# The first stage of a hybrid decoder step: x blocks and token halves in turn, and a convolution state summed on VectorE

## The chip, the cores and the metric

The kernel runs on one core of one Trainium2 chip. The metric is the device time of one execution in microseconds (us); the median of several runs is compared. One further execution was recorded by the hardware profiler, and all rows below are from it.

## The reference

One step of a decoder layer for two request groups: 512 prompt tokens, and 8 sample requests with one new token each (520 token columns in all), D_MODEL 1024, all float32.

```
xn = RMSNorm(x); q | k | v | glu_in | gates = xn @ w_in
A: three groups of dilated sliding-window attention (8 heads x 64), merged by softmax weights, @ w_attn_out
u = glu_a * sigmoid(glu_b)                       # 1024 channels
B: causal depthwise convolution of u, width 31 -> LayerNorm -> swish -> @ w_conv_out
   prompt: zeros to the left of u; sample: the 30 rows of state_conv to the left of the new u
h = x + (sigmoid(g_A) * A + sigmoid(g_B) * B) @ w_o
y = h + relu(RMSNorm(h) @ w_ff1)^2 @ w_ff2
```

It also returns the new key and value windows and the last 30 rows of u. For a sample token the convolution is the sum over 30 state rows times 30 taps per channel, plus tap 31 times the new u, plus a bias.

## The kernel before

Activations lie with channels on partitions and 520 tokens along the free axis, in two halves of 260 (`HT`). Each product is made from a high part rounded to fp32r and the remainder: x is held as `x_high` and `x_low`, each weight tile of 1024 x 128 as `w_high` and `w_low`. A *unit* (`unit`, L673) is one weight tile against all tokens: 8 k tiles, three products (high-high, high-low, low-high) and two halves, 48 matmuls. For each unit SP loads the raw tile (`load`, L457), ScalarE rounds it (`cast`, L1008), VectorE subtracts (`split`, L1284). There are two slots; a load waits for the split two units back, a cast for the end of the unit that used its slot.

Each engine has its own program, written out in order; semaphores alone tie them together, so a waiting instruction holds everything behind it on its engine. The stages are: the first stage (x is squared, normalised, transposed, split), the GLU stage (16 units; loops of four units, `Fori(0, 4)`), four rounds of q, k, v and gates (`qkv_pair`, `act_pair`, `dve_pair`), and then the convolution, attention and feed-forward products.

In the first stage x comes in five blocks (four of 128 tokens, one of 8). ScalarE squares all five (L1026) with a root after each (L1029), then rounds the transposed blocks from PSUM (L1035). VectorE scales a block (`x_scale`, L1308 to L1312) and takes the low part (`x_part`, L1176). TensorE transposes a block (L704); behind block 1 stand 8 transposes of the channel rows (the convolution taps and four vectors, L710), which wait for five DMAs, and behind block 4 stand 16 transposes of the state rows (L717), which ScalarE copies (L1044). VectorE multiplies the state by the taps and sums it (L1360, L1362) before the first GLU split.

In the GLU stage VectorE does for each four units: a split per unit, the product u after every second unit (L1376), and 8 of the 31 taps for each of the two new channel tiles (`glu_taps`, `tap` L1184): 4 after the first product, 4 in the next unit, 8 after the second product. The other taps follow in `dve_pair`, where the squares of a q or k tile are split (L1238, L1240) for TensorE's sums (L579). Behind GLU three small operations finish the sample tokens' convolution (L1386 to L1390).

On SP the order is: x and the gain row, weights 0 and 1, the channel rows (L473, L475), the state rows in one DMA (L476), weights 2 and 3, and then the loads of the loops. POOL waits for the end of the sample convolution before it starts to load keys (L1604).

Of the kernel before, what the change touches and what calls it, by code (L numbers as in the profile page):

```python
# [46 lines left out]
F32 = mybir.dt.float32  # L47
# [68 lines left out]
def build_step(nc, x_prompt, x_sample, cache_k1, cache_v1, cache_k2, cache_v2, cache_k3, cache_v3,  # L116
# [13 lines left out]
    with ctx:  # L130
# [63 lines left out]
        state_rows, at = place("state_rows", [120, 2, D], F32, at)  # L194
# [23 lines left out]
        state, at = place("state", [P, KT, TS, CW - 1], F32, at)  # L218
        assert at <= 212863 - 64, at
# [71 lines left out]

        def pair(n):

            return ps[:, 2 * n:2 * n + 2, 0:HT]
# [25 lines left out]
        state_in = sem("state_in")  # L320
        qkg_in = sem("qkg_in")
# [14 lines left out]
        state_tr = sem("state_tr")  # L336
        state_done = sem("state_done")
# [112 lines left out]
        def _(sp):  # L450
# [221 lines left out]
        def _(pe):  # L672
            def unit(a, b, it, out, high, low, ready=None, k0=0, first=True, last=True, cols=None, part=None):  # L673
# [10 lines left out]
                for k in (range(nk) if part is None else (part,)):  # L684
# [3 lines left out]
                    for n, (w, x) in enumerate(((wh, high), (wh, low), (wl, high))):  # L688
                        for h in range(2):
# [6 lines left out]
            for i in range(5):  # L696
                n = P if i < NB else TS
                pe.wait_ge(x_scaled, i + 1)
                if i == 3:
                    pe.wait_ge(chan_done, 1)  # L700
                if i == 4:
                    pe.wait_ge(x_low_done, 1)
                for k in range(KT):
                    mm = pe.transpose(ps[:, 2 * (i % 4) + k // 4, (k % 4) * P:(k % 4) * P + n],  # L704
                                      xn_tok[0:n, i % 2, k * P:(k + 1) * P], ident[0:n, 0:n])
                mm.then_inc(x_tr, 1)
                if i == 1:
                    pe.wait_ge(chan_in, 16 * 5)
                    for k in range(KT):
                        mm = pe.transpose(ps[:, 7, k * NCV:(k + 1) * NCV], chan_rows[:, k * P:(k + 1) * P], ident[0:NCV, 0:NCV])  # L710
                    mm.then_inc(chan_tr, 1)

            pe.wait_ge(x_low_done, 4)
            pe.wait_ge(state_in, 16)
            for k in range(KT):
                for h in range(2):
                    mm = pe.transpose(ps[:, 4 + k // 2, (k % 2) * 240 + h * 120:(k % 2) * 240 + (h + 1) * 120],  # L717
                                      state_rows[:, h, k * P:(k + 1) * P], ident[0:120, 0:120])
            mm.then_inc(state_tr, 1)
            pe.wait_ge(x_low_done, 5)  # L720


            with pe.Fori(0, 4) as it:
                for j in range(4):
                    if j == 2:
                        pe.wait_ge(state_done, 1)
                    pe.wait_ge(u_done, at_(j // 2 + 1, 2, it))
                    unit(U_GLU + j, 4, it, pair(j), x_high, x_low).then_inc(unit_done, 1)
            pe.wait_ge(u_done, 7 + 2)
# [277 lines left out]
        def _(act):  # L1007
# [10 lines left out]

            act.wait_ge(consts, 1)
            act.wait_ge(dve_c, 1)  # L1020
            for i in range(5):
# [5 lines left out]
                if i:  # L1027
                    act.wait_ge(x_var, i)
                    act.activation(x_rstd[:, i - 1:i], x_rstd[:, i - 1:i], ACT.Sqrt).then_inc(x_sd, 1)  # L1029
            act.wait_ge(x_var, 5)  # L1030
            act.activation(x_rstd[:, 4:5], x_rstd[:, 4:5], ACT.Sqrt).then_inc(x_sd, 1)
            for i in range(5):
                n = P if i < NB else TS
                act.wait_ge(x_tr, i + 1)
                act.activation(x_high[:, :, i * P:i * P + n],  # L1035
                               ps[:, 2 * (i % 4):2 * (i % 4) + 2, :].rearrange("p h (k c) -> p (h k) c", k=4)[:, :, 0:n],
                               ACT.Copy).then_inc(x_high_done, 1)
                if i == 1:
                    act.wait_ge(chan_tr, 1)
                    act.activation(chan[:, :, :], ps[:, 7, 0:KT * NCV], ACT.Copy).then_inc(chan_done, 1)  # L1040
                if i in (2, 3):
                    cast(i - 2, 0, 0)
            act.wait_ge(state_tr, 1)
            act.activation(state[:, :, :, :].rearrange("p (h k) b r -> p h (k b r)", h=4), ps[:, 4:8, 0:480], ACT.Copy).then_inc(state_done, 1)  # L1044
# [131 lines left out]
        def x_part(dve, i):  # L1176
# [3 lines left out]
            dve.tensor_tensor(x_low[:, :, i * P:i * P + n],  # L1180
                              ps[:, 2 * (i % 4):2 * (i % 4) + 2, :].rearrange("p h (k c) -> p (h k) c", k=4)[:, :, 0:n],
# [19 lines left out]
        def dve_pair(dve, split, tt, t2):  # L1201
# [32 lines left out]
            for i in range(9):  # L1234
                split(U_QKV + PER_T * t2 + i + 2, 2 * PER_T, tt)
                if i < 6:
# [4 lines left out]
                                      ALU.subtract).then_inc(sq_split, 1)  # L1241
                if 1 <= i <= 6:
# [40 lines left out]
        def _(dve):  # L1283
# [31 lines left out]
            x_variance(0)  # L1315
            for i in range(5):
                if i + 1 < 5:
                    x_variance(i + 1)
                dve.wait_ge(x_sd, i + 1)
                dve.reciprocal(x_rinv[:, i:i + 1], x_rstd[:, i:i + 1]).then_inc(x_rs, 1)  # L1320
                if i == 0:
# [437 lines left out]
```

## Time and profile before

| | |
|---|---|
| median of 3 runs | 1051.63 us (1049.58 to 1053.15) |
| the profiled execution | 1053.37 us, span 1051.6 us |
| TensorE matmuls busy | 1008.1 us (96%), x8334 |
| VectorE busy | 602.4 us (57%), x904 |
| ScalarE busy | 434.2 us (41%), x712 |
| POOL busy | 140.9 us (13%) |
| mean granted TensorE clock | 0.990 |

PE is TensorE, PEld its weight loads, DVE VectorE, ACT ScalarE, SPq the queue of SP. "Idle before" is the time the engine stood before an instruction, with what ended it. The granted clock is a share of full speed (2.4 GHz).

### The profile page before, as it was taken

To read this page: it belongs to the slowest core of one execution; us is meant where nothing else is said; L and a number is where in the kernel's file an instruction comes from. 1 tells how busy PE (TensorE), PEld (TensorE's weight loads), DVE (VectorE), ACT (ScalarE), POOL (GpSimd) and SP (SyncE) were. 2 spreads that over 40 slices of the span, in tenths; PEclk is the share of its full clock that TensorE was granted. 3 is DMA by queue.
4 is the path that set the end of the run, shared out by engine and by line. 5 is a ranking of instruction groups with operands and counts; after the bars stand their busy time and mean duration, and the time that the engine had idled before them with its cause. 6 is when DMAs were issued, how large, how long until landed. Compare 5 with 4: busy or idle time off the path is not lost.

```text
span 1051.6 us, 21887 instructions
## 1 busy us (share of the span) xinstructions
PE 1008.1 (96%) x8334; PEld 978.7 (93%) x8334; DVE 602.4 (57%) x904; ACT 434.2 (41%) x712; POOL 140.9 (13%) x211
## 2 busy tenths in 40 slices
PE   2999999999989999999999999999999999999998
PEld 2899999899879989989988989999999999999998
DVE  3677789688668868967744454554432234443221
ACT  4433334644544463465731443354522124542221
POOL 4000010330240033036210031300000000000010
PEclk9999999999989999999999999999999999999999
DMA  6223586778579478656654222543444434344442
GB/s 184 81 82 98 174 268 214 189 244 293 169 178 347 134 195 280 223 132 172 184 163 172 88 66 80 162 149 125 144 139 131 148 122 150 122 147 132 159 140 70
DMA packets 173667, 169.58 MB, mean 161 GB/s; under 512 B 8506, under 2 KB 163418, under 8 KB 170887
## 3 DMA queue, kind: packets, MB, share of 16 engines
q1 hardware_dynamic: 163271, 138.49, 41.6%
q0 software_dynamic: 10320, 30.09, 10.5%
q8 instruction: 47, 0.77, 0.3%
q14 instruction: 29, 0.24, 0.1%
HBM read 159.19 MB, written 64.86 MB: 213 GB/s over the span
## 4 chain that ended last, share of the span: by engine, by line
PE 88%; ACT 3%; issue 2%; DMA 2%; DVE 2%; SPq 1%; POOL 1%; DVEq 0%; ACTq 0%
PE ps L690 79%; PE ps L630 2%; PE ps L617 1%; DMA w_raw<-in_w_in_dram 1%; DMA chan_rows<-in_norm_g_dram 1%; PE ps L579 1%; PE ps L586 1%; ACT w_high L1012 1%; POOL gate_a L1701 1%; PE ps L807 1%; PE ps L604 1%; PE ps L608 1%; PE ps L796 1%; ACT v_tok L929 0%; DVE conv L1195 0%
## 5 line engine op out<-in xcount | busy, mean ns | idle before, releaser
L1287 DVE TENSOR_TENSOR w_low<-w_raw,w_high 128x1024 fp32r<-128x1024 f32 x152 | 188.6, 1241 | 316.0 <-ACT w_high L1012 315.4
L1012 ACT ACTIVATE w_high<-w_raw 128x1024 fp32r<-128x1024 f32 x152 | 161.0, 1059 | 480.6 <-PE ps L690 461.6
L690 PE MATMUL ps<-x_high,w_high 128*128 128x260 f32 x1600 | 329.7, 287 | 7.7 <-issue 4.0
L690 PE MATMUL ps<-x_high,w_low 128*128 128x260 f32 x1600 | 323.7, 284 | 0.0
L690 PE MATMUL ps<-x_low,w_high 128*128 128x260 f32 x1600 | 323.0, 284 | 0.0
L690 PEld LDWEIGHTS ps<-x_high,w_high 128*128 128x128 f32 x1600 | 248.5, 190 | 13.4 <-issue 9.0
L690 PEld LDWEIGHTS ps<-x_high,w_low 128*128 128x128 f32 x1600 | 248.0, 190 | 0.0
L690 PEld LDWEIGHTS ps<-x_low,w_high 128*128 128x128 f32 x1600 | 247.8, 189 | 0.0
L1195 DVE SCALAR_TENSOR_TENSOR conv<-u_in,chan,conv x240 | 167.9, 746 | 9.4 <-DVE conv L1195 7.9
L690 PE MATMUL ps<-hid_high,w_high 128*128 128x260 f32 x512 | 103.7, 284 | 0.0
L690 PE MATMUL ps<-hid_high,w_low 128*128 128x260 f32 x512 | 103.1, 283 | 0.0
L690 PE MATMUL ps<-hid_low,w_high 128*128 128x260 f32 x512 | 103.0, 283 | 0.0
L690 PEld LDWEIGHTS ps<-hid_high,w_high 128*128 128x128 f32 x512 | 78.8, 189 | 0.2
L690 PEld LDWEIGHTS ps<-hid_high,w_low 128*128 128x128 f32 x512 | 78.9, 188 | 0.0
L690 PEld LDWEIGHTS ps<-hid_low,w_high 128*128 128x128 f32 x512 | 78.8, 188 | 0.0
L690 PE MATMUL ps<-c_high,w_high 128*128 128x260 f32 x256 | 53.1, 289 | 1.8 <-DVE gate_a L1488 1.8
L690 PE MATMUL ps<-c_low,w_high 128*128 128x260 f32 x256 | 52.9, 289 | 0.0
L690 PE MATMUL ps<-c_high,w_low 128*128 128x260 f32 x256 | 52.6, 288 | 0.0
L1722 POOL DMA_DIRECT2D out_dram<-y_tok x6 | 4.8, 796 | 350.1 <-ACT ys_tok L1166 350.1
L690 PEld LDWEIGHTS ps<-c_high,w_high 128*128 128x128 f32 x256 | 40.6, 194 | 4.1 <-issue 2.3
L690 PEld LDWEIGHTS ps<-c_high,w_low 128*128 128x128 f32 x256 | 40.7, 194 | 0.0
L690 PEld LDWEIGHTS ps<-c_low,w_high 128*128 128x128 f32 x256 | 40.6, 194 | 0.0
(245 smaller groups left out, 1048.8 us busy)
## 6 DMA issues: line engine op xcount, KB each, us to landing
w_raw<-in_w_in_dram SPq DMA_DIRECT2D x68, 512.0 KB, 4.4
w_raw<-in_w_ff_dram SPq DMA_DIRECT2D x64, 512.0 KB, 4.0
out_dram<-in_cache_v_dram SPq DMA_DIRECT2D x64, 256.0 KB, 7.9
out_dram<-in_cache_k_dram SPq DMA_DIRECT2D x64, 256.0 KB, 4.0
out_dram<-in_cache_k_dram SPq DMA_DIRECT2D x8, 1022.0 KB, 8.8
out_dram<-in_cache_v_dram SPq DMA_DIRECT2D x8, 1022.0 KB, 9.9
k<-in_cache_k_dram POOLq DMA_DIRECT2D x8, 512.0 KB, 9.0
q<-new_qkv POOLq DMA_DIRECT2D x8, 512.0 KB, 7.7
```

Source lines behind the costliest of these rows:

```text
L579: mm = pe.matmul(ps[:, nb, 0:HT], head_ones_r[:, :], part[:, i % 2, h * HT:(h + 1) * HT], start=part is sq_high, stop=part is sq_low)
L586: mm = pe.transpose(ps[:, nb, blk * P:(blk + 1) * P], src[:, blk * P:(blk + 1) * P], ident[:, :])
L604: mm = pe.matmul(ps[:, hh, 2 * P - n:2 * P], qk[hp, 0, here], qk[hp, 3, k0:k0 + n], start=True, stop=True)
L608: mm = pe.matmul(ps[:, hh, (g + 1) * P:(g + 2) * P], qk[hp, g, here], qk[hp, 3 + g, here], start=True, stop=True)
L617: mm = pe.transpose(ps[:, nb, n * P:(n + 1) * P], probs[:, hh, n * P:(n + 1) * P], ident[:, :])
L630: mm = pe.matmul(ps[hp, nb, here], v_tok[:, kb, g, hp], probs_t[:, hh, n * P:(n + 1) * P], start=first, stop=last)
L690: mm = pe.matmul(out[:, h, :], w[:, k, n0:n0 + P], x[:, k0 + k, h * HT:(h + 1) * HT], start=(first and k == 0 and n == 0), stop=(last and ...
L796: mm = pe.matmul(ps[32 * b:32 * (b + 1), 4 + half, :], s_prob_t[0:n, g, 4 * half + b, :], v_tiles[g][0:n, 4 * half + b, :], start=g == 0, ...
L807: mm = pe.matmul(ps[:, 6 + y, :], head_sel[:, j - 1, :], row_w[:, y, :, :].rearrange("p b c -> p (b c)"), start=True, stop=True)
L1012: act.activation(w_high[a % 2][:, :, :], w_raw[a % 2][:, :, :], ACT.Copy).then_inc(cast_done, 1)
L1195: dve.scalar_tensor_tensor(dst, src, w, dst, ALU.mult, ALU.add).then_inc(tap_done, 1)
L1287: dve.tensor_tensor(w_low[a % 2][:, :, :], w_raw[a % 2][:, :, :], w_high[a % 2][:, :, :].bitcast(F32), ALU.subtract).then_inc(split_done, 1)
```

## The change

The state tile, its 16 transposes and its copy go. State rows and taps are loaded as rows of 64 channels, 16 partitions per request; VectorE multiplies and sums them after the second four GLU units, and two matmuls with every second column of the identity bring the sums to channels on partitions in the last four. In the first stage ScalarE and VectorE treat one block after the other; TensorE runs transposes of the identity (`warm`) between the blocks, and the first two units are run by token halves, the first halves before blocks 3 and 4 are transposed. The channel rows are transposed after those. TensorE's first and last GLU rounds are written out. The second four taps of each second tile move into the next unit, the very last into `dve_pair`, whose outer loop is written out. ScalarE loads its tables by hand. SP loads weights 2 and 3 ahead of the state.

```diff
-            sp.dma_start(state_rows[:, :, :], state_conv[0].rearrange("(h b) r c -> (b r) h c", h=2)).then_inc(state_in, 16)
             for u in range(2, 4):
                 load(u, 0, 0, win[:, :, COL_GA + (u % 2) * D + P:COL_GA + (u % 2) * D + 2 * P])
+            for b in range(TS):
+                sp.dma_start(state_rows[b * 16:(b + 1) * 16, :, :], state_conv[0, b].rearrange("r (q e) -> q r e", e=E)).then_inc(state_in, 16)
+                sp.dma_start(tap_rows[b * 16:(b + 1) * 16, :, :], conv_w[0, 0:CW - 1].rearrange("r (q e) -> q r e", e=E)).then_inc(tap_rows_in, 16)
...
+            def x_transposes(i):
                 n = P if i < NB else TS
                 pe.wait_ge(x_scaled, i + 1)
+                if i == NB:
+                    pe.wait_ge(x_low_done, 3)
...
+            def warm(count):
+                for n in range(count):
+                    pe.transpose(ps[:, 7, 0:P], ident[:, :], ident[:, :])
+
+            warm(26)
+            x_transposes(0)
+            warm(8)
+            x_transposes(1)
+            warm(8)
+            x_transposes(2)
+            warm(18)
+            pe.wait_ge(x_low_done, 3)
+            unit(U_GLU, 0, 0, pair(0), x_high, x_low, hs=(0,))
+            x_transposes(3)
+            x_transposes(4)
+            unit(U_GLU + 1, 0, 0, pair(1), x_high, x_low, hs=(0,))
+            pe.wait_ge(chan_in, 16 * 5)
...
+            unit(U_GLU, 0, 0, pair(0), x_high, x_low, hs=(1,)).then_inc(unit_done, 1)
+            unit(U_GLU + 1, 0, 0, pair(1), x_high, x_low, hs=(1,)).then_inc(unit_done, 1)
+            pe.wait_ge(chan_done, 1)
+            unit(U_GLU + 2, 0, 0, pair(2), x_high, x_low).then_inc(unit_done, 1)
+            unit(U_GLU + 3, 0, 0, pair(3), x_high, x_low).then_inc(unit_done, 1)
...
+                if j == 2:
+                    pe.wait_ge(sconv, 2)
+                    by_parity = ident[:, :].rearrange("p (n o) -> p n o", o=2)
+                    for o in range(2):
+                        mm = pe.matmul(ps[o * E:(o + 1) * E, 7, SC_COL:SC_COL + KT * TS], state_sum[:, :], by_parity[:, :, o], start=True, stop=True)
+                    mm.then_inc(sconv, 1)
...
+            act.preload_act_table_set("sqrt_and_others")
...
+            x_square(0)
+            x_square(1)
+            x_round(0)
+            x_square(2)
+            x_round(1)
+            cast(0, 0, 0)
+            x_round(2)
+            x_square(3)
+            cast(1, 0, 0)
+            x_square(4)
+            x_round(3)
+            x_round(4)
+            act.preload_act_table_set("sigmoid_and_others")
+            act.wait_ge(chan_tr, 1)
...
+            x_inverse(0)
+            dve.wait_ge(gain_in, 16)
+            x_scale(0)
+            x_inverse(1)
+            x_scale(1)
+            x_part(dve, 0)
+            x_inverse(2)
+            x_scale(2)
+            x_part(dve, 1)
             split(0, 0, 0)
+            x_part(dve, 2)
+            x_inverse(3)
+            x_scale(3)
+            split(1, 0, 0)
+            x_inverse(4)
+            x_scale(4)
             x_part(dve, 3)
             x_part(dve, 4)
...
                         glu_taps(n, j // 2, 0, it)
-                        if j == 3:
-                            glu_taps(n, 1, 1, it)
                     elif j == 2:
                         glu_taps(it * 2, 0, 1, it)
+                    elif b:
+                        glu_taps(it * 2 - 1, 1, 1, it - 1)
+
+            glu_four(0, 0)
+            with dve.Fori(1, 2) as it:
+                glu_four(4, it)
...
+            dve.tensor_tensor(state_rows[:, :, :], state_rows[:, :, :], tap_rows[:, :, :], ALU.mult).then_inc(sconv, 1)
+            dve.wait_ge(sconv, 1)
+            dve.tensor_reduce(state_sum[:, :], state_rows[:, :, :].rearrange("p r e -> p e r"), AX.X, ALU.add).then_inc(sconv, 1)
+            with dve.Fori(2, 4) as it:
+                glu_four(4, it)
...
+                    if i == 0 and tt == 0 and t2 == 0:
+                        glu_taps(7, 1, 1, 3)
```

Here `x_square(i)` is the square, the wait for VectorE's variance and the root of block i; `x_inverse(i)` is the variance, the wait for the root and the reciprocal; `x_round(i)` is the rounding of a transposed block.

## Rows read from the trace of the kernel before

**Rows 1.** Two stretches: us; busy PE, PEld, DVE, ACT, POOL; clock, DMA share, GB/s.

```profile
0.00:33.10 33.10, 11.55 (x64) 10.69 (x65) 16.10 (x42) 15.16 (x25) 13.11 (x32) 0.97 0.60 163
33.10:126.60 93.50, 93.48 (x767) 92.87 (x766) 66.23 (x79) 31.86 (x31) 0.00 (x0) 0.99 0.35 103
```

**Rows 2.** TensorE's waits: what waited for whom, us in total, times, longest.

```profile
PE ps L704 <- DVE xn_tok L1312: 12.4, 1, 12.4
PE ps L710 <- DMA chan_rows<-in_norm_g_dram: 6.8, 1, 6.8
PE ps L690 <- issue: 4.0, 1, 4.0
...
PE ps L717 <- DVE x_low L1180: 2.3, 1, 2.3
PE ps L579 <- DVE sq_low L1240: 1.9, 1, 1.9
```

**Rows 3.** The chain of waits: start us, us, what.

```profile
23.97 1.91 PE ps L704 x8
...
30.64 2.82 PE ps L717 x16
...
179.69 0.87 PE ps L586 x8
```

**Rows 4.** ScalarE in order of time: start us, us, what, idle before.

```profile
4.49 1.28 ACT L1026 ACT_TABLE_LOAD   x1 [4.49 <-DMA x_tok<-in_x_prompt_dram]
...
8.03 1.06 ACT L1026 ACTIVATE junk<-x_tok 128x1024 f32<-128x1024 f32 x1 [1.09 <-DMA x_tok<-in_x_prompt_dram]
...
16.12 1.02 ACT L1035 ACTIVATE x_high<-ps 128x1024 fp32r<-128x1024 f32 x1 [0.57 <-PE ps L704]
...
39.87 1.06 ACT L1012 ACTIVATE w_high<-w_raw 128x1024 fp32r<-128x1024 f32 x1 [3.30 <-PE ps L690]
45.63 1.06 ACT L1012 ACTIVATE w_high<-w_raw 128x1024 fp32r<-128x1024 f32 x1 [4.71 <-PE ps L690]
```

**Rows 5.** VectorE in order of time, first stage.

```profile
10.73 0.16 DVE L1320 RECIPROCAL x_rinv<-x_rstd 128x1 f32<-128x1 f32 x1 [1.36 <-ACT x_rstd L1029]
11.01 1.28 DVE L1312 SCALAR_TENSOR_TENSOR xn_tok<-x_tok,x_rinv,gain 128x1024 f32<-128x1024 f32 x1
...
35.36 2.16 DVE L1360 TENSOR_TENSOR state<-state,chan 128x1920 f32<-128x1920 f32 x1 [2.28 <-ACT state L1044]
37.55 2.15 DVE L1362 TENSOR_REDUCE conv<-state 128x64 f32<-128x1920 f32 x1
```

**Rows 6.** The DMA queue of SP in order of time.

```profile
1.29 0.42 SPq L454 DMA_DIRECT2D gain<-in_norm_g_dram  x1
...
3.90 2.95 SPq L460 DMA_DIRECT2D w_raw<-in_w_in_dram  x2
...
29.48 77.21 SPq L460 DMA_DIRECT2D w_raw<-in_w_in_dram  x14
```

**Rows 7.** Issue to landing: the gain row, then the weight tiles up to 70 us.

```profile
DMA to landing us min/median/max: 5.2/5.2/5.2
DMA to landing us min/median/max: 3.6/3.8/10.5
```

**Rows 8.** Busy time and granted clock in two short stretches (columns as in rows 1).

```profile
31.00:34.60 3.60, 3.60 (x22) 3.60 (x21) 2.02 (x9) 1.11 (x1) 0.00 (x0) 0.55 0.86 245
140.50:144.00 3.50, 3.48 (x16) 3.48 (x17) 3.47 (x6) 1.33 (x2) 1.22 (x2) 0.51 0.94 284
```

**Rows 9.** Weight loads of the state transposes: ns min, median, max, first and last start.

```profile
L717 PEld LDWEIGHTS ps<-ident,state_rows x16: 138/202/231, 30.6 to 32.8; 120*128 120x128 f32 x16
```

**Rows 10.** VectorE in order of time, around the fifth GLU unit.

```profile
62.07 0.75 DVE L1195 SCALAR_TENSOR_TENSOR conv<-u_in,chan,conv  x1 [0.18 <-DVE conv L1195]
...
67.40 1.22 DVE L1287 TENSOR_TENSOR w_low<-w_raw,w_high 128x1024 fp32r<-128x1024 f32 x1
```

**Rows 11.** DMA from 52 to 64 us: queue, packets, MB, share of 16 engines.

```profile
q1 hardware_dynamic: 2080, 1.05, 30.1%
```

More of the change, by code:

```diff
@@ L217, in build_step @@
         at = GEND
-        state, at = place("state", [P, KT, TS, CW - 1], F32, at)
-        assert at <= 212863 - 64, at
         k01, at = place("k01", [P, 2, TS, P], F32, QR + 4 * 14400)
@@ L672, in _, with unit @@
         def _(pe):
-            def unit(a, b, it, out, high, low, ready=None, k0=0, first=True, last=True, cols=None, part=None):
+            def unit(a, b, it, out, high, low, ready=None, k0=0, first=True, last=True, cols=None, part=None, hs=(0, 1)):
                 if not part:
@@ L688, in unit @@
                     for n, (w, x) in enumerate(((wh, high), (wh, low), (wl, high))):
-                        for h in range(2):
+                        for h in hs:
                             mm = pe.matmul(out[:, h, :], w[:, k, n0:n0 + P], x[:, k0 + k, h * HT:(h + 1) * HT],
@@ L695, in _ @@
             pe.wait_ge(consts, 1)
-            for i in range(5):
+            def x_transposes(i):
                 n = P if i < NB else TS
                 pe.wait_ge(x_scaled, i + 1)
[L699 to L702, printed above, removed]
+                if i == NB:
+                    pe.wait_ge(x_low_done, 3)
                 for k in range(KT):
-                    mm = pe.transpose(ps[:, 2 * (i % 4) + k // 4, (k % 4) * P:(k % 4) * P + n],
-                                      xn_tok[0:n, i % 2, k * P:(k + 1) * P], ident[0:n, 0:n])
+                    out = ps[:, 2 * i + k // 4, (k % 4) * P:(k % 4) * P + n] if i < NB else ps[:, 4, k * TS:(k + 1) * TS]
+                    mm = pe.transpose(out, xn_tok[0:n, i % 2, k * P:(k + 1) * P], ident[0:n, 0:n])
@@ L724, in _ @@
+            unit(U_GLU + 3, 0, 0, pair(3), x_high, x_low).then_inc(unit_done, 1)
+            with pe.Fori(1, 3) as it:
                 for j in range(4):
-                    if j == 2:
-                        pe.wait_ge(state_done, 1)
                     pe.wait_ge(u_done, at_(j // 2 + 1, 2, it))
                     unit(U_GLU + j, 4, it, pair(j), x_high, x_low).then_inc(unit_done, 1)
+            for j in range(4):
+                pe.wait_ge(u_done, j // 2 + 1 + 2 * 3)
+                if j == 2:
[4 more added lines that the diff above has]
+                    mm.then_inc(sconv, 1)
+                unit(U_GLU + 12 + j, 0, 0, pair(j), x_high, x_low).then_inc(unit_done, 1)
@@ L1016, in done, with x_square @@
                 act.wait_ge(unit_done, at_(a + 1 + 2, b, it))
+            act.preload_act_table_set("sqrt_and_others")
             act.wait_ge(consts, 1)
             act.wait_ge(dve_c, 1)
-            for i in range(5):
+            def x_square(i):
                 n = P if i < NB else TS
@@ L1026, in _, with x_round @@
                 act.activation(junk[0:n, :], x_tok[0:n, i, :], ACT.Square, accum_out=x_ss[0:n, i:i + 1]).then_inc(x_sq, 1)
[L1027 to L1032, printed above, removed]
+                act.wait_ge(x_var, i + 1)
+                act.activation(x_rstd[:, i:i + 1], x_rstd[:, i:i + 1], ACT.Sqrt).then_inc(x_sd, 1)
+            def x_round(i):
                 n = P if i < NB else TS
                 act.wait_ge(x_tr, i + 1)
[L1035 to L1044, printed above, removed]
+                act.activation(x_high[:, :, i * P:i * P + n], x_psum(i), ACT.Copy).then_inc(x_high_done, 1)
+            x_square(0)
[12 more added lines that the diff above has]
+            act.wait_ge(chan_tr, 1)
+            act.activation(chan[:, :, :], ps[:, 5, 0:KT * NCV], ACT.Copy).then_inc(chan_done, 1)
             with act.Fori(0, 4) as it:
@@ L1368, in glu_taps, with glu_four @@
                     tap(dve, n, k, at_(second * GLU_TAPS + k, 2 * GLU_TAPS, it))
-            with dve.Fori(0, 4) as it:
+            def glu_four(b, it):
                 for j in range(4):
-                    split(U_GLU + j + 2, 4, it)
+                    split(U_GLU + j + 2, b, it)
                     n = it * 2 + j // 2
                     if j % 2:
-                        dve.wait_ge(glu_sig_done, at_(j // 2 + 1, 2, it))
+                        dve.wait_ge(glu_sig_done, at_(j // 2 + 1, b // 2, it))
@@ L1388, in _ @@
+            dve.wait_ge(sconv, 5)
             dve.tensor_tensor(sc, sc, glu_sig[:, 0, 0:64].rearrange("p (k b) -> p k b", k=KT), ALU.add).then_inc(sconv, 1)
-            dve.wait_ge(sconv, 4)
-            dve.tensor_tensor(sc, sc, bias_b, ALU.add).then_inc(sconv, 1)
-            with dve.Fori(0, 2) as tt:
+            for tt in range(2):
                 for t2 in range(2):
-                    dve_pair(dve, split, tt, t2)
+                    dve_pair(dve, split, tt, t2, glu_taps)
             for j in range(8):
```

62 lines of the change are left out of this document (22 added, 40 removed).

## The prediction

> **What bounds the kernel now.** I read the busy share by stage first. From 33.1 to 126.6 us TensorE is busy 93.48 of 93.5 us: there the projections of the gated-linear-unit stage (GLU, 16 units of 48 matmuls) run back to back, so nothing but fewer or faster matmuls shortens that stretch. In the first 33.1 us TensorE is busy 11.55 us [rows 1]. The list of TensorE's waits says what it stands for: 12.4 us for the first normalised x block, 6.8 us for the channel rows' DMA, 2.3 us before the state transposes; and 1.9 us at L579, where the stage after GLU takes over, for a VectorE result [rows 2]. The chain of waits runs through just these: DMA to 22.9 us, transposes, VectorE, the state transposes (2.82 us) and then units without a break [rows 3]. So the first stage is bound by latencies and by queue order, and the GLU stage by TensorE.
>
> The unit is the yardstick: ScalarE casts the next weight tile the moment a unit ends, at 39.87 (unit 0) and 45.63 us (unit 1) [rows 4], so a unit is 5.77 us at full clock and half a unit 2.88.
>
> **The change: first stage.** Removed from TensorE's path are the 6.8 us (the channel transposes now stand behind two half units) and the state transposes with their wait and their ScalarE copy. I step through the new order with durations from [rows 3 to 5]; three small operations (variance, root, reciprocal, 0.16 each) with their hand-overs I put at 0.8 us, an estimate, and TensorE's 8 transposes at 1.0 us fast (0.87 at 179.7 us) or 1.9 slow.
> - x block 0 is there at 4.5 us, where ScalarE now has its table (1.28 us saved, and a second load at the first root). Square to 5.7, small ones to 6.5; the gain row lands at 1.29 + 5.2 = 6.5 [rows 6, 7]; scale 1.28: 7.8, against 12.3 before.
> - Block 1 lands at 8.0: square 9.2, small 10.0, scale 11.3, transposes 12.4. ScalarE rounds block 0 to 11.0, squares block 2 to 12.2; VectorE takes block 0's low part to 12.5, small 13.2, scale 14.4; transposes 15.5. Rounding 1 and weight cast 0 (its tile landed by 4.3 + 10.5 = 14.9 at the latest [rows 6, 7]) bring ScalarE to about 15.6, rounding 2 to 16.6. VectorE: low part 1 to 15.7, split 0 to 16.9, low part 2 to 18.1.
> - Half unit 0 starts at 18.1 and ends at 21.0. Beside it ScalarE squares block 3, VectorE scales it (20.1) and splits weight 1 (21.3). Transposes 3 end at 22.0; block 4 is scaled only at 23.3, so TensorE stands 1.3 us; transposes 4 to 24.2, half unit 1 to 27.1, channel transposes (rows there since 22.9) to 28.0, and the other two halves to 33.8.
>
> Unit 1 ends at 33.8 instead of 45.6: **-11.8 us**. Bounds: if each of some ten hand-overs in this ladder is 0.2 us longer, -9.8; if block 4 is early and the last wait goes, -13.
>
> What hides the rest: the 26, 8, 8 and 18 added transposes lie in TensorE's waits. At the slow pace (1.91/8 = 0.24 us) the first 26 run from about 1.9 to 8.1 us, 0.3 behind block 0, which costs nothing as block 1's landing sets the next step; the 18 would, all slow, end near 20 and delay half unit 0 by 2 us. The sigmoid table load (1.28) and the copy of the channel rows fall in ScalarE's wait from 24.5 to 30.9. Weight 2 is cast at 30.9 and split at 33.3, 0.5 us before its unit; the load that feeds it is issued at 16.9, not 29.5 as before.
>
> **Clock.** TensorE's granted clock is 0.55 from 31.0 to 34.6 us, after a 2.3 us stand, and 0.51 from 140.5 to 144.0 after the 1.9 us stand [rows 2, 8]: each fall to the 1.2 GHz level costs 3.5 us times 0.45 to 0.49, about 1.6 us. In the new order TensorE still stands for 0.6 to 1.4 us some four times. I take **+1.0 us** for half units at the lower level, between 0 and 3.2 (two falls).
>
> The Trainium skill (TensorE: Matmul & The Clock Gate, Part 4: PE-mode transpose) speaks against the change: full clock "doesn't engage for transpose-mode", so warming transposes would warm nothing. The trace differs: since 22.9 us TensorE had run nothing but transposes, with a stand of 2.3 us, and of the state transposes' weight loads some took 138 and others 231 ns [rows 9], with the granted clock at 1.00 up to 31.0 and 0.55 behind it [rows 8]; so it had come to the higher level on transposes alone. By the rule the time would be the first rival's below.
>
> **VectorE in the GLU stage.** The tap halves keep their number: 8 per tile, 0.75 + 0.18 = 0.93 us apart [rows 10], now 4 behind each split instead of 4, 4 and 8. Before, the 8 taps let the split at 67.40 end at 68.6, where unit 4 ended at 39.87 + 5 x 5.77 = 68.7: 0.1 us to spare. At one place, behind the second four units, the state product and sum now stand in the queue: 2.16 + 2.15 = 4.3 us [rows 5], where 4 taps (3.7 us) have gone. The split queued behind them is 0.6 us later than before, with 0.1 to spare: **+0.6 us** once, as VectorE's load of four units (16 taps 14.9, 4 splits 4.6, 2 products 2.0: 21.5 of 23.1 us) lets it catch up. Bounds: 0, and 2.7 if the sum, which now reads with a stride, takes twice as long.
>
> **Hand-over to the next stage.** The last 4 taps of GLU move behind the first squared tile's split. VectorE had reached the result that TensorE waited 1.9 us for behind 8 taps; with 4 taps (3.7 us) less it is 1.8 us early, so the wait goes and with it the fall of the clock: -1.9 - 1.6 = **-3.5 us**, from which I keep 0.1 for the next tile's low part, which the moved taps make late. **-3.4**, between -3.5 and -1.9 (the clock falls elsewhere). POOL's queue waits for the state sum's last step and starts its key loads about 3.5 us earlier against TensorE; nobody waits for that.
>
> **State by matmul.** Two matmuls of 64 columns in the last GLU round: **+0.4 us** (two cold weight loads of 0.2), between 0.2 and 0.8.
>
> **DMAs.** The state load goes, and 16 loads stand in SP's queue between weights 3 and 4. Each has 16 x 30 pieces of 256 B, 7,680 pieces or 480 per DMA engine. The nearest row is two weight tiles: 2,080 packets of 512 B took 30.1% of 16 engines in 12 us, 27.8 ns each [rows 11]; by bytes alone it would be 13.9. I take 27.8, 13.3 us. The engine that carries the channel rows has them done at 22.9, its 64 pieces each of weights 2 and 3 (1.8 us each) at 26.5, the state at 39.8, weight 4 at 41.6, and some 1.5 us to land: 43.1. Weight 4 has to be there at 42.9 (unit 4 starts at 45.3, cast and split 2.4). **+0.2 us**, between 0 (13.9 ns) and 14 (twice the row).
>
> Peeling the first and last GLU rounds and VectorE's outer loop makes code longer. No branch of TensorE's GLU loop shows a wait; the long loop has one of 4.0 us [rows 2], which stays. I take 0, between 0 and 4.
>
> **Sum.** -11.8 + 1.0 + 0.6 - 3.4 + 0.4 + 0.2 = -13.0 us. The profiled execution took 1053.37 us (span 1051.6): 1040.4. It lay 1.7 us above the median of the runs, 1051.63; by the median it is 1038.6. Everything behind GLU hangs on TensorE's progress and moves along. I give **1039**.
>
> **Rivals.**
> 1. The warming transposes don't hold the clock. Then the 18 slow ones delay half unit 0 by 2 us and two or three falls are paid, 3 to 5 us in place of 1.0: about 1043 to 1045. Against it: the 138 ns loads [rows 9]. For it: four stands between the blocks.
> 2. ScalarE and VectorE wait for one another in every block of the ladder, and the hand-overs add 2 us, or VectorE doesn't catch up behind the state sum (2 us more): 1041 to 1043. For it: 21.5 of 23.1 us.
> 3. The other side: the small state pieces hold the load queue. One mechanism: above 28 ns a piece weight 4 is late, each further ns costs 0.5 us, and TensorE stands at unit 4. At 55.6 ns (twice the row) the stall is 14 us and the time 1052; from 61 ns it is slower than before by over 3 us, 1055 and more. For it: the pieces are half of any in that row and all go through the one queue. Against it: nothing in the rows shows that a smaller piece takes longer than a larger one.
>
> The Trainium skill (DMA: Bandwidth & Descriptors, Specifications) puts line rate at 512 B or more, with a read-modify-write below. No run here shows that yet; by it, taken as twice the row, the time would be the third rival's 1052.
>
> **Chances.** Forecast (1035.5 to 1041.5) 0.57; rival 1 0.14; rival 2 0.10; rival 3 0.15, of which 0.04 still leaves a gain over 3.2 us, 0.06 none that shows, 0.05 a loss; better than the forecast, down to 1033, 0.04. The range 1035 to 1046 leaves out the upper part of rival 3 and the lowest case. 0.3% (3.2 us) is about what a measurement of this kernel can tell from no change: faster 0.89, same 0.06, slower 0.05.
>
> **What would show it.** TensorE's waits for the channel rows and at L579 gone; half unit 0 at 18 us, unit 1 ended near 34, each unit still 5.77 us after it; granted clock without a fall behind GLU; VectorE's state product near 52 us and at most one stand of 0.6 us after it. Wrong if weight 4 is waited for, if the first half unit starts after 21 us, or if VectorE is waited for in several units behind the state sum.

## The result, and the profile after

The changed kernel took **1047.43 us** (median of 8 runs, 1043.84 to 1049.39) against 1052.82 for the kernel before beside it (8 runs): ratio **0.9946** [0.9933, 0.996]. That is 5.4 us faster, where 13 were forecast. The predicted 1039, and its range 1035 to 1046, lie below that.

The profiled executions differ by 7.46 us (1053.37 and 1045.91). To see where, I compare the start of ScalarE's weight casts, which follow the ends of the units, in both traces:

| changed minus before, us | forecast | measured |
|---|---|---|
| unit 1 ended | -10.8 | -13.0 |
| unit 4 ended | -10.6 | -3.6 |
| one unit before the hand-over | -9.6 | -2.4 |
| one unit behind the hand-over | -13.0 | -6.1 |
| last weight cast | -13.0 | -7.5 |

All that was gained by unit 1 and lost again lies in one place, between units 1 and 4. The two largest of TensorE's waits in the changed kernel (what waited for whom, us in total, times, longest) against [rows 2]:

```profile
PE ps L699 <- DVE w_low L1326: 7.7, 2, 6.4
PE ps L713 <- DVE xn_tok L1351: 4.2, 4, 1.3
```

The 12.4, 6.8, 2.3 and 1.9 us of before are gone; in place of the first stand 4.2 us in four short waits. New is a stand of 6.4 us for a weight tile's low part (L699 is the projection, L690 before), and one of 1.3 us for the low part of a later tile. The chain of waits tells what the first hangs on (start us, us, what):

```profile
38.15 1.27 SPq L487
...
39.63 0.07 SPq L467
...
39.80 8.24 DMA w_raw<-in_w_in_dram
...
50.51 9.51 PE ps L699 x54
```

L486 and L487 issue the state and tap loads, L467 the weight tiles. Weight 4 is issued only at 39.8 us, behind sixteen of them, lands after 8.2 us, is cast and split, and unit 4 starts at 50.5 instead of some 44.1. ScalarE's casts, answering to [rows 4], show the same gap (start us, us, what, idle before):

```profile
32.61 1.06 ACT L1041 ACTIVATE w_high<-w_raw 128x1024 fp32r<-128x1024 f32 x1 [1.80 <-PE ps L699]
...
48.14 1.06 ACT L1041 ACTIVATE w_high<-w_raw 128x1024 fp32r<-128x1024 f32 x1 [13.98 <-DMA w_raw<-in_w_in_dram]
```

The price goes on behind the stand. In the windows (columns as in [rows 1]) TensorE is busy 26.59 of the first 33.1 us, stands from 44 to 50, and then runs at a granted clock of 0.50, the 1.2 GHz level, up to 56:

```profile
0.00:33.10 33.10, 26.59 (x210) 25.20 (x211) 17.71 (x43) 16.94 (x27) 11.38 (x32) 1.00 0.91 177
33.10:44.00 10.90, 10.90 (x92) 10.80 (x90) 4.64 (x6) 1.06 (x2) 0.00 (x0) 1.00 1.43 99
44.00:50.00 6.00, 0.11 (x1) 0.00 (x0) 0.77 (x1) 1.46 (x2) 0.00 (x0) 0.71 0.85 167
50.00:56.00 6.00, 5.49 (x25) 5.49 (x26) 5.82 (x9) 1.14 (x2) 0.00 (x0) 0.50 0.31 91
```

Half speed for 6 us is 3.0 us: 6.4 + 3.0 = 9.4, the whole drop from -13.0 to -3.6.

The DMA view from 26 to 30 us, when nothing but state and tap pieces moves, answers to [rows 11] (all packets by size; then the queue, packets, MB, share of 16 engines):

```profile
DMA packets 1526, 0.38 MB, mean 95 GB/s; under 512 B 1526, under 2 KB 1526, under 8 KB 1526
q1 hardware_dynamic: 1526, 0.38, 145.6%
```

1,526 pieces in 4 us over 16 engines is one piece per engine every 42 ns; 27.8 was taken. A share above 100% says that the packets of one engine overlap, so the time of a packet is not its price: formed as in the prediction (share of the engines' time by number of packets) it would be 61 ns here.

### The profile page after: what moved, and what is told of

Its sections match the earlier page's. It is cut to its first block, busy times and chain, and to the rows that moved or that the text cites. A ratio compares the mean times of both kernels' runs of the same rounds, so it can differ in the third digit from the quotient of the medians.

```text
span 1044.2 us, 21418 instructions
## 1 busy us (share of the span) xinstructions
PE 1010.2 (97%) x8382; PEld 980.6 (94%) x8382; DVE 603.9 (58%) x904; ACT 421.8 (40%) x703; POOL 139.4 (13%) x211
## 4 chain that ended last, share of the span: by engine, by line
PE 86%; ACT 3%; DVE 3%; DMA 3%; issue 2%; SPq 2%; POOL 1%; ACTq 0%; DVEq 0%
PE ps L699 78%; DMA w_raw<-in_w_in_dram 2%; PE ps L639 2%; PE ps L626 1%; ACT w_high L1041 1%; SPq L487 1%; PE ps L588 1%; DVE w_low L1326 1%; PE ps L595 1%; SPq L486 1%; POOL gate_a L1752 1%; PE ps L836 1%; PE ps L613 1%; DMA x_tok<-in_x_prompt_dram 1%; PE ps L617 1%
## 5 line engine op out<-in xcount | busy, mean ns | idle before, releaser
L699 PE MATMUL ps<-x_high,w_high 128*128 128x260 f32 x1600 | 332.5, 288 | 15.4 <-DVE w_low L1326 7.7
L699 PE MATMUL ps<-x_high,w_low 128*128 128x260 f32 x1600 | 326.3, 284 | 0.0
L699 PE MATMUL ps<-x_low,w_high 128*128 128x260 f32 x1600 | 325.6, 284 | 0.0
L699 PEld LDWEIGHTS ps<-x_high,w_high 128*128 128x128 f32 x1600 | 249.3, 190 | 21.2 <-issue 8.5
L699 PEld LDWEIGHTS ps<-x_low,w_high 128*128 128x128 f32 x1600 | 249.0, 190 | 0.0
L699 PEld LDWEIGHTS ps<-x_high,w_low 128*128 128x128 f32 x1600 | 249.0, 190 | 0.0
L1232 DVE SCALAR_TENSOR_TENSOR conv<-u_in,chan,conv 128x512 f32<-128x512 f32 (+1 forms) x240 | 167.9, 747 | 5.2 <-DVE conv L1232 3.6
L699 PE MATMUL ps<-hid_high,w_high 128*128 128x260 f32 x512 | 103.7, 284 | 0.0
L699 PE MATMUL ps<-hid_high,w_low 128*128 128x260 f32 x512 | 103.1, 283 | 0.0
L699 PE MATMUL ps<-hid_low,w_high 128*128 128x260 f32 x512 | 103.0, 283 | 0.0
L699 PEld LDWEIGHTS ps<-hid_high,w_high 128*128 128x128 f32 x512 | 78.9, 189 | 0.2
L699 PEld LDWEIGHTS ps<-hid_high,w_low 128*128 128x128 f32 x512 | 78.9, 188 | 0.0
L699 PEld LDWEIGHTS ps<-hid_low,w_high 128*128 128x128 f32 x512 | 78.8, 188 | 0.0
L699 PE MATMUL ps<-c_high,w_high 128*128 128x260 f32 x256 | 53.1, 289 | 1.8 <-DVE gate_a L1539 1.8
L699 PE MATMUL ps<-c_low,w_high 128*128 128x260 f32 x256 | 52.7, 288 | 0.0
L699 PE MATMUL ps<-c_high,w_low 128*128 128x260 f32 x256 | 52.4, 287 | 0.0
L699 PEld LDWEIGHTS ps<-c_high,w_high 128*128 128x128 f32 x256 | 40.6, 194 | 4.1 <-issue 2.3
L699 PEld LDWEIGHTS ps<-c_low,w_high 128*128 128x128 f32 x256 | 40.6, 194 | 0.0
L699 PEld LDWEIGHTS ps<-c_high,w_low 128*128 128x128 f32 x256 | 40.4, 193 | 0.0
## 6 DMA issues: line engine op xcount, KB each, us to landing
out_dram<-in_cache_k_dram SPq DMA_DIRECT2D x8, 1022.0 KB, 10.1
```

The costliest lines, as they stand in the source:

```text
L699: mm = pe.matmul(out[:, h, :], w[:, k, n0:n0 + P], x[:, k0 + k, h * HT:(h + 1) * HT], start=(first and k == 0 and n == 0), stop=(last and ...
L1232: dve.scalar_tensor_tensor(dst, src, w, dst, ALU.mult, ALU.add).then_inc(tap_done, 1)
```

## The experiments

Two explanations of the late weight stood at first. **A:** the sixteen loads stand ahead of weight 4 in the one queue that SP issues from, so another queue would cure it. **B:** the loads move slowly wherever they are issued, and weight 4 is late because it shares the way with them or comes behind them. Later B had to be split: slow for the size of a piece (256 B), or for where the pieces go (each load writes 16 partitions). The table gives what each kernel left; the columns are the milestones of the table above (profiled execution) and the ratio of all runs to before.

| kernel | unit 1 | unit 4 | before hand-over | behind | last | median us | ratio |
|---|---|---|---|---|---|---|---|
| changed | -13.0 | -3.6 | -2.4 | -6.1 | -7.5 | 1047.43 | 0.9946 [0.9933, 0.996] |
| e1 | -13.0 | -13.0 | -11.7 | -15.4 | -15.4 | 1038.13 | 0.9878 [0.986, 0.9895] |
| e2 | -13.0 | -4.1 | -2.9 | -6.6 | -6.8 | 1046.51 | 0.9951 [0.9933, 0.997] |
| e3 | -13.0 | -13.0 | -11.9 | -15.5 | -13.9 | 1037.62 | 0.986 [0.9839, 0.9881] |
| e7 | -13.1 | -7.6 | -6.4 | -10.1 | -10.6 | 1042.63 | 0.9904 [0.9882, 0.9925] |
| e8 | -13.1 | -13.1 | -11.9 | -15.6 | -14.9 | 1036.30 | 0.9837 [0.9816, 0.9859] |
| e5 | -11.6 | -11.6 | -10.2 | -13.9 | -16.9 | 1037.47 | 0.9871 [0.9853, 0.9888] |
| e6 | 0.5 | 0.5 | -0.3 | -4.0 | -4.9 | 1049.13 | 0.9974 [0.9959, 0.999] |
| e4 | -13.0 | -13.0 | -11.7 | -15.4 | -14.9 | 1036.42 | 0.9845 [0.9826, 0.9865] |
| e9 | -13.0 | -13.0 | -13.4 | -17.1 | -18.7 | 1036.33 | 0.9849 [0.9829, 0.9869] |
| e10 (e1 again) | -13.0 | -13.0 | -11.6 | -15.3 | -13.1 | 1036.54 | 0.9844 [0.9824, 0.9863] |

**e1: the loads between the weight loads.** One pair behind each of weight loads 4 to 11, and the state product and sum one group of four units later.

```diff
-            for b in range(TS):
-                sp.dma_start(state_rows[b...], ...); sp.dma_start(tap_rows[b...], ...)
-            with sp.Fori(1, 4) as it:
+            for it in range(1, 4):
                 for j in range(4):
                     load(U_GLU + 4 * it + j, ...)
+                    b = 4 * it + j - 4
+                    if b < TS: (the two loads of sample b)
-            with dve.Fori(1, 2) as it:     # the state step stands behind this loop
+            with dve.Fori(1, 3) as it:
```

> The changed kernel with the 16 state and tap loads put one pair behind each of the weight loads 4 to 11 (not all before weight 4), and the state product and sum moved four units later. Theory A (the small pieces stand ahead of weight 4 in SP's queue and cost TensorE 6.4 us of standing and 3 us of low clock): no wait at unit 4; unit 3 ends near 44 us and the time is 8 to 9 us below the changed kernel's, about 1038 to 1039 where the changed one has 1047. Theory B (weight 4 is late for another reason: the engine that carries the channel rows, or the early start itself): unit 4 still waits 4 us or more, gain under 3 us. Either way the 1.3 us behind the state sum stay.

TensorE's waits up to 150 us (without those of the first blocks):

```profile
PE ps L757 <- DVE state_sum L1434: 0.9, 1, 0.9
PE ps L701 <- DVE w_low L1328: 0.7, 1, 0.7
```

The 6.4 us stand and the clock's fall behind it are gone, and unit 4 ends 13.0 us earlier than before. With the loads issued behind the weights that are needed first, nothing of the 9.4 us is left. The state step, four units later, now shows two waits of 1.6 us together, where one of 1.3 was expected to stay.

**e2: the loads of the changed kernel from POOL's queue**, after the second split, instead of SP's. Everything else stays.

```diff
-            for b in range(TS): (16 loads on sp, ahead of weight 4)
...
+            pool.wait_ge(split_done, 4)
+            for b in range(TS): (the same 16 loads on pool)
```

> The changed kernel with the same 16 loads issued at the same point of the work but from POOL's queue, so that SP's queue holds weights only. Theory A (order in the one queue): weight 4 is issued near 32 us, shares the engines with the pieces and lands before 42; no wait at unit 4, time about 1038 to 1040. Rival (the engines' time is the limit, whatever the queue): weight 4 lands only behind the pieces, near 46 to 48 us, and the time stays near 1046 to 1048.

```profile
PE ps L696 <- DVE w_low L1323: 7.7, 2, 6.4
```

```profile
DMA packets 155, 0.40 MB, mean 100 GB/s; under 512 B 51, under 2 KB 51, under 8 KB 155
q0 software_dynamic: 155, 0.40, 108.2%
```

The first fence is a row of TensorE's waits, the second the DMA view from 26 to 30 us. A fell: the same 6.4 us, although SP issued weight 4 at 32.4 us. Its tile landed 15.7 us later, among loads that moved at 100 GB/s, and this in packets of some 2.6 KB (0.40 MB by 155), ten times those of SP's queue. That was a first hint that the size of a packet is not what slows them, and no more: the kernel still names pieces of 256 B.

**e3: half the pieces.** The tap loads are left out, and with them the sample tokens' convolution.

```diff
-                sp.dma_start(tap_rows[b * 16:(b + 1) * 16, :, :], ...)
...
-            dve.tensor_tensor(state_rows, state_rows, tap_rows, ALU.mult)
+            dve.tensor_tensor(state_rows, state_rows, state_rows, ALU.mult)
```

> The changed kernel without the 8 tap loads (the state rows are multiplied by themselves, so the sample tokens' convolution is left out): half the pieces, all else in place. Theory A with 42 ns a piece and engine (what 13,204 packets from 20 to 60 us suggest): the queue is free of pieces about 10 us earlier, near 31 us, weight 4 lands near 37 and unit 4 doesn't wait; 8 to 9 us below the changed kernel, as e1. If the price lay in a fixed cost of the loads' start and not in the pieces, half of them would leave a wait of 3 us or more.

```profile
PE ps L698 <- DVE w_low L1325: 1.3, 1, 1.3
```

```profile
DMA packets 1770, 0.44 MB, mean 110 GB/s; under 512 B 1770, under 2 KB 1770, under 8 KB 1770
```

The first row is the only one of TensorE's waits for a split, the one behind the state sum; the second is the DMA view from 26 to 30 us. With half the transfer weight 4 is there in time: the late weight is a matter of how long the loads take, and 9.4 of the 9.8 us between the two medians lie there (-13.0 against -3.6 at unit 4). The fixed cost of each load's start, which was the rival, would have left a wait of 3 us or more, and none is left.

**e7: the same bytes into the same 16 partitions in pieces of 512 B; e8: pieces of 256 B, each load over 120 partitions.**

```diff
 e7 (the state load; the tap load likewise)
+   sp.dma_start(state_rows[b * 16:(b + 1) * 16, :, :].rearrange("q r e -> q (r e)").rearrange("q (r e) -> q r e", e=2 * E),
+                state_conv[0, b].rearrange("r c -> (r c)").rearrange("(r q e) -> q r e", q=16, e=2 * E)).then_inc(state_in, 16)
 e8 (the state load; the tap load likewise)
+   w = 4 if b < TS - 1 else 2
+   c = 4 * b
+   sp.dma_start(state_rows[0:120, c:c + w, :], state_conv[0, b].rearrange("r c -> (r c)").rearrange("(r p e) -> p r e", p=120, e=E)[:, 0:w, :]).then_inc(state_in, 16)
...
```

Neither computes the sample tokens' convolution. e8's last pair of loads is half as long, so that it moves 7,200 pieces in place of 7,680.

> The changed kernel with the 16 loads in the same place and with the same bytes to the same 16 partitions each, but in pieces of 512 B, 240 to a load (the rows land in another order, so the sample tokens' convolution is wrong in this run). e2 showed that the queue doesn't matter: the loads move 94 GB/s from 22 to 43 us whichever queue holds them. Theory P (each 256 B piece costs an engine 42 ns): half as many pieces take about half the time, 8 to 11 us, weight 4 is there in time, no wait at unit 4, about 1038 to 1039. Theory D (the 16 destination partitions of a load set the rate, whatever the piece): still some 20 us at 94 GB/s, unit 4 waits 6 us, about 1046 to 1048.

> The changed kernel with the 16 loads in the same place and in pieces of 256 B, each load spread over 120 partitions, 4 pieces to each (15 DMA engines, 480 pieces to an engine as before; the rows land in another order, so the sample tokens' convolution is wrong in this run). Theory P (42 ns a piece): 20 us as before, unit 4 waits about 6 us, 1046 to 1048. Theory D (the 16 partitions of a load): the rate rises well above 94 GB/s, the lump is over by 35 us, unit 4 doesn't wait, about 1038 to 1039.

The DMA view from 26 to 30 us and the row of TensorE's waits for a split, of e7:

```profile
DMA packets 920, 0.44 MB, mean 110 GB/s; under 512 B 58, under 2 KB 920, under 8 KB 920
```

```profile
PE ps L701 <- DVE w_low L1328: 5.0, 2, 3.8
```

and of e8:

```profile
DMA packets 3218, 0.80 MB, mean 200 GB/s; under 512 B 3218, under 2 KB 3218, under 8 KB 3218
```

```profile
PE ps L701 <- DVE w_low L1328: 1.3, 1, 1.3
```

Twice the piece into the same 16 partitions gives 110 instead of 95 GB/s, and a stand of 3.8 us stays; as e3's 256 B pieces moved at 110 too, the size of the piece is not shown to count at all. Pieces of 256 B spread over 120 partitions move at 200 GB/s, 3,218 of them in the 4 us that held 1,526 in the changed kernel, and the stand is gone. So it is the narrow destination that holds the rate down.

The issues on SP's queue agree (start us, us; first the changed kernel, then e8):

```profile
32.87 1.32 SPq L487 DMA_DIRECT2D tap_rows<-in_conv_w_dram  x1
```

```profile
29.23 0.55 SPq L489 DMA_DIRECT2D tap_rows<-in_conv_w_dram  x1
```

The changed kernel's first three such issues took 0.6 us or less; from then on most took 1.1 to 1.4, the pace at which the loads moved, and so weight 4's turn came only at 39.8 us. In e8 a load of 120 KB every 0.6 us is 205 GB/s: there the issuing itself may be the limit, and 200 GB/s is only the least that 120 partitions take.

What the runs leave open: e7 and e8 also change the order in which memory is read. Weight tiles, in pieces of 512 B to 128 partitions, land whole (512 KB) in as little as 3.6 us [rows 7], 146 GB/s with all latency in it, so pieces of e7's size are not slow by themselves; whether the order of reading has a part in the 95 to 110 GB/s, no run separates.

The Trainium skill (SBUF — State Buffer, Door 1: The DMA port swizzle) says that the rate of a transfer goes by how many of sixteen ports its partitions reach, and gives 104 GB/s for partitions 0 to 15, measured on transfers of 1 MiB. The 95 to 110 GB/s of four kernels with 16 partitions a load, of 120 KB each, agree. By that figure the 1.97 MB of the sixteen loads would take 18.9 us, an estimate, where the prediction took 13.3. The Trainium skill's 512 B rule (DMA: Bandwidth & Descriptors, Specifications), weighed in the prediction, is not what decided here: e8's 256 B pieces moved faster than e7's 512 B pieces.

**e5: e1 without the 60 identity transposes.**

```diff
-            warm(26)
...
-            warm(8)      # twice, and warm(18)
```

> e1 without the 60 identity transposes. My theory (they bring TensorE to the higher clock): the first half unit runs at the lower one, its 24 matmuls at 0.22 in place of 0.12 us, for 3 us or so, and block transposes at 0.21 in place of 0.12: unit 1 ends 2 to 3.5 us later than in e1 and the time is 2 to 3 us higher. The skill's rule (transposes don't raise the clock): no difference within 0.5 us.

TensorE in order of time, of the changed kernel (start us, us, what, idle before; L719 is the added, L713 the block's transposes):

```profile
7.93 1.09 PE L713 MATMUL ps<-ident,xn_tok 128*128 128x128 f32 x8 [1.21 <-DVE xn_tok L1351]
...
15.02 2.13 PE L719 MATMUL ps<-ident 128*128 128x128 f32 x18
17.56 0.39 PE L699 MATMUL ps<-x_high,w_high 128*128 128x260 f32 x1 [0.41 <-DVE x_low L1218]
17.79 0.28 PE L699 MATMUL ps<-x_low,w_high 128*128 128x260 f32 x1
```

and of e5:

```profile
8.05 1.94 PE L715 MATMUL ps<-ident,xn_tok 128*128 128x128 f32 x8 [8.05 <-DVE xn_tok L1349]
...
18.52 0.58 PE L701 MATMUL ps<-x_high,w_high 128*128 128x260 f32 x1 [2.38 <-DVE x_low L1216]
18.90 0.42 PE L701 MATMUL ps<-x_low,w_high 128*128 128x260 f32 x1
...
21.46 0.28 PE L701 MATMUL ps<-x_low,w_high 128*128 128x260 f32 x1
```

With the added transposes eight transposes take 1.09 us and a matmul 0.28; without them 1.94 and 0.42. They bring unit 1 forward by 1.4 us (13.0 against 11.6), more than the 0.5 of the rule and less than the 2 to 3.5 forecast: in e5 the matmuls reach 0.28 us at 21.46, within the first half unit, which was forecast to be slow to its end. The 2 to 3 us in the total did not come: the two kernels can't be told apart there (0.9871 and 0.9878). The granted clock reads 1.00 in both stretches, so here only the durations tell the pace. The Trainium skill's rule that transposes don't bring the full clock (TensorE: Matmul & The Clock Gate, Part 4: PE-mode transpose) is not what these rows show. The page speaks of a transpose mode; the trace names these instructions MATMUL, and whether they run in that mode no run shows.

**e6: the kernel before, with the tap halves shifted and nothing else.**

```diff
-            with dve.Fori(0, 4) as it: (tap halves 4, 4 and 8)
+            glu_four(0, 0)
+            with dve.Fori(1, 4) as it: glu_four(4, it)      # 4 behind each split
...
+                    if i == 0 and tt == 0 and t2 == 0: glu_taps(7, 1, 1, 3)
```

> The kernel before with the shifted tap halves alone (and VectorE's outer loop written out, which the shift needs). The traces of before and after differ by 3.7 us at the hand-over behind GLU. My theory (the wait of 1.9 us at L579 and the fall of the clock behind it go): 3.5 us below before, about 1048.5 to 1049. Rival (the gain at the hand-over was due to the earlier arrival or is given back at the next clock fall): less than 1 us.

TensorE's waits up to 150 us, all of them:

```profile
PE ps L704 <- DVE xn_tok L1314: 12.5, 1, 12.5
PE ps L710 <- DMA chan_rows<-in_norm_g_dram: 6.6, 1, 6.6
PE ps L717 <- DVE x_low L1180: 2.1, 1, 2.1
```

The wait at L579 is gone, and the hand-over alone gives 3.7 us (from -0.3 to -4.0) where 3.5 was forecast. Another 0.8 us came that was not: in the kernel before every fourth weight cast is late by 0.26 us (6.03 us apart instead of 5.77), behind VectorE's eight taps in a row; with 4 and 4 it isn't. TensorE's weight loads of the kernel before show the wait, for the split that starts at 67.40 [rows 10]:

```profile
68.68 0.30 PEld L690 LDWEIGHTS ps<-x_high,w_high 128*128 128x128 f32 x2 [0.22 <-DVE w_low L1287]
```

**e4: e1 with the state product and its sums on POOL instead of VectorE.**

```diff
-            dve.tensor_tensor(state_rows, state_rows, tap_rows, ALU.mult); dve.tensor_reduce(state_sum, ...)
...
+            pool.tensor_tensor(state_rows, state_rows, tap_rows, ALU.mult)
+            (six additions in place, one into state_sum)
```

> e1 with the state product and its sum on POOL, as one product and seven adds over rows of 64 (POOL stands idle there), in place of VectorE's product and strided sum. In e1 TensorE still waits 0.7 us for a split behind the state sum and 0.9 us for the sum itself. If VectorE's 5.8 us are what remains: both waits gone, 1.6 us below e1, about 1036 to 1037. If POOL's work slows VectorE beside it, or POOL is not done when TensorE needs the sum: a wait in its place, no gain.

POOL and VectorE in order of time, and the row of TensorE's waits:

```profile
77.77 4.34 POOL L1653 TENSOR_TENSOR state_rows<-state_rows,tap_rows 128x1920 f32<-128x1920 f32 x1 [65.10 <-DMA tap_rows<-in_conv_w_dram]
82.19 2.58 POOL L1656 TENSOR_TENSOR state_rows<-state_rows 128x960 f32<-128x960 f32 x1
```

```profile
78.06 4.59 DVE L1235 SCALAR_TENSOR_TENSOR conv<-u_in,chan,conv  x1 [0.18 <-DVE conv L1235]
82.58 3.27 DVE L1329 TENSOR_TENSOR w_low<-w_raw,w_high 128x1024 fp32r<-128x1024 f32 x1
```

```profile
PE ps L702 <- DVE w_low L1329: 1.4, 1, 1.4
```

The work left VectorE's queue and not VectorE's time: beside POOL's product one tap took 4.59 us instead of 0.75 [rows 10], a split beside its additions 3.27 instead of 1.22, and TensorE stood 1.4 us for it, in place of e1's 1.6. At the hand-over the two kernels stand level (15.4): the second of the two forecasts came true. The Trainium skill (SBUF — State Buffer, Who interferes with whom) states that a VectorE instruction with two inputs in SBUF contends with a GpSimd instruction that reads there; these rows agree.

**e9: e1 with the product one pair of units ahead of the sum; e10: e1 again, on the same chip.**

```diff
+                        if state and j == 1:      # within the third four units
+                            dve.tensor_tensor(state_rows, state_rows, tap_rows, ALU.mult)
...
-            dve.tensor_tensor(state_rows, state_rows, tap_rows, ALU.mult)
             dve.tensor_reduce(state_sum, ...)
```

> The pairs of state and tap loads one behind each of weight loads 4 to 11, as in the kernel that waited 0.9 us for the state sum and 0.7 us for a split behind it; here VectorE's product (2.15 us) comes one pair of units before the strided sum (3.6 us) and no longer right ahead of it. Theory (VectorE has some 1.4 us free per pair of units, so the two jobs in one block stand 1.6 us and the same jobs a pair apart stand little): the two waits of TensorE together 0 to 0.4 us, TensorE after the hand-over some 16 to 16.8 us earlier than in the kernel before (15.4 with the block), median 1036.0 to 1037.5. Rival (VectorE is full in these units, so each us of state work shows wherever it stands): the waits together again 1.4 to 1.8 us, 15.4 us at the hand-over, 1038.

> The same kernel as the first with the pairs between the weight loads (product and sum in one block behind the third four units), beside the one with the two jobs apart on the same chip. Both theories: waits of 0.9 and 0.7 us, 15.4 us at the hand-over, 1037.5 to 1038.5; the difference to the other kernel is what the theories disagree on (1.2 to 1.6 us or none).

TensorE's waits of e9 up to 150 us, all of them:

```profile
PE ps L715 <- DVE xn_tok L1353: 4.5, 4, 1.7
PE ps L721 <- POOL ones L1624: 1.9, 1, 1.9
PE ps L701 <- DVE x_low L1220: 0.4, 1, 0.4
```

Both waits of e1 are gone, and at the hand-over e9 is 1.75 us ahead of e10 (17.1 against 15.3), a little more than the 16 to 16.8 that the theory of free time per pair of units forecast; the rival fell. In the total (1036.33 and 1036.54) 1.75 us don't show: behind the hand-over e9's profiled execution gained another 1.7 and e10's lost 2.2. e9 is the version that I would keep, for its waits; by the total it can't be told from e10 or e4. Against the changed kernel it has the same work and other places for it, and the two intervals to before, 0.9849 [0.9829, 0.9869] and 0.9946 [0.9933, 0.996], lie apart.

## Why the prediction was wrong

The step that failed is **the DMAs**: it priced the state and tap pieces at 27.8 ns each and took +0.2 us (bounds 0 and 14) for the wait on weight 4. The runs showed +9.4 us there, because loads into 16 partitions moved at 95 GB/s, a piece per engine every 42 ns. The other steps held in their mechanism, with sizes that were off by up to 2.2 us.

- **First stage and clock** (forecast -11.8 + 1.0): -13.0. Half unit 0 started at 17.56 (18.1 forecast), and TensorE stood 0.74 us for block 4 where 1.3 was taken, so the ladder ended near its bound. No half unit ran slowly, where 1.0 us was taken for the clock: stands of up to 1.3 us took nothing from TensorE's pace once it was up. Block 4's transposes, and the weight loads of the added transposes, which show the pace coming up (ns min, median, max; first and last start):

```profile
22.32 0.66 PE L713 MATMUL ps<-ident,xn_tok 8*128 8x8 f32 x8 [0.74 <-DVE xn_tok L1351]
```

```profile
L719 PEld LDWEIGHTS ps<-ident x26: 140/230/230, 1.9 to 6.3; 128*128 128x128 f32 x26
```

- **DMAs** (+0.2): **+9.4**. The prediction took its price from the time of 512 B packets that go to full tiles, and its doubt was the piece's size. At 42 ns the 480 pieces of an engine take 20.1 us in place of 13.3, which is 6.8 more; the stand was 6.4. That 16 partitions of each destination make the price, e8 against e7 shows. The third rival's own line, 0.5 us for each ns above 28, comes to the same. What that line left out is the fall of the clock behind the stand, 3.0 us more, although the clock step had priced such a fall, behind a stand of 1.9 us, at 1.6. So the step named the right wait and the right queue with the wrong price, and the outcome lies in the part of the third rival that was given 0.04. The "against it" was true and beside the point: a smaller piece isn't what takes longer. (No row shows the 1.5 us "to land" in that sum.)
- **State sum on VectorE** (+0.6): +1.5. The product took 2.15 us as forecast, the sum with a stride 3.61 where 2.15 was taken [rows 5]; the bound of the sum's time (twice as long, 4.3) was nearer. It also came at 82.4 us and not near 52: by the prediction's own ladder unit 7, whose product VectorE takes before it, ends at 33.8 + 6 x 5.77 = 68.4, and the late weight added 9.4. VectorE in order of time:

```profile
82.43 2.15 DVE L1430 TENSOR_TENSOR state_rows<-state_rows,tap_rows 128x1920 f32<-128x1920 f32 x1
84.61 3.61 DVE L1432 TENSOR_REDUCE state_sum<-state_rows 128x64 f32<-128x1920 f32 x1
88.14 1.21 DVE L1326 TENSOR_TENSOR w_low<-w_raw,w_high 128x1024 fp32r<-128x1024 f32 x1
```

The split behind it is the 1.3 us row of TensorE's waits; ScalarE's casts there are 7.31 us apart instead of 5.77, so 1.5 in all. (Four splits at 1.22 [rows 10] are 4.9 us and not the 4.6 of the prediction, which leaves 1.3 us free in four units and not 1.6.)
- **Tap halves within GLU** (0): -0.8, three late splits of 0.26 us that went (e6). The prediction read 0.1 us to spare at the split of 67.40; TensorE had waited 0.22 us for it. (The unit that ends at 68.7 is unit 5 by the count that starts with unit 0 at 39.87, not unit 4.)
- **State by matmul** (+0.4): 0.4; the casts around it are 6.21 us apart, 5.77 without it.
- **Hand-over** (-3.4): -3.7, in the changed kernel and in e6 alike.

Summed: -13.0 + 9.4 + 1.5 - 0.8 + 0.4 - 3.7 = -6.2 us behind the hand-over (-6.1 measured). Without the DMA term the kernel would have stood at -15.6, and e3, which takes that term away, stands at -15.5 there. The other terms, -13.2 in the forecast, were thus 2.4 us too cautious together; that hid a part of the miss and is no merit of the forecast.

Open: the time behind the hand-over, which no step here touches, moved by -1.4 us in the changed kernel's profiled execution, by -3.0 in e5's and by +2.2 in e10's. Runs of one kernel scatter as much (1043.84 to 1049.39), so no experiment here was read from it.

## What to carry to other kernels

Price a transfer by the row of one that goes to as many partitions, in bytes per us of the busy queue; neither the packet's size nor its share of the engines stands for it. Where a load isn't needed soon, issue it behind the loads that are, spread between them. Ask of each new stand how long it is: 6.4 us cost 3.0 more at the lower clock, 3.8 us 1.7 more (e7: 5.5 lost by unit 4), 1.9 us 1.8 more (the hand-over, 3.7 in e6), 1.3 us nothing more.

## What the runs showed of the hardware that I had not expected

- Loads into 16 partitions moved at 95 to 110 GB/s in 256 B pieces, at 110 in 512 B pieces and at 100 from POOL's queue in packets of 2.6 KB; over 120 partitions at 200 or more in 256 B pieces. The loads went in pairs to eight different groups of partitions, with several in flight at once (one issued every 1.3 us, each landed after 8.9); the rate stayed there all the same.
- A sum of 128x1920 to 128x64 took 3.61 us reading with a stride and 2.15 us [rows 5] reading in order.
- POOL reading SBUF held single VectorE instructions for its own length: 0.75 became 4.59 us beside an instruction of 4.34.
